# A two-layer encoder trunk: GpSimd's matrix work moved to ScalarE and VectorE, the first gather cut finer, the inverse roots of the second norm fused, filler products added on TensorE

## The chip, the cores and the metric

The kernel runs on one core of one Trainium2 chip. The metric is the device time of one execution in microseconds (us). The engines of the core are TensorE (PE in the rows, PEld its weight loads), VectorE (DVE), ScalarE (ACT), GpSimd (POOL) and SyncE (SP), whose queue issues almost all transfers. A "q" behind a name (SPq, DVEq, PEq, POOLq) is that engine's sequencer.

## The reference, cut to what matters

Everything is float32: 256 tokens of width 1024, two layers. A layer is a mixing half and an expert half.

```python
h = rmsnorm(x, norm_mix_g[l])
q_c, kv_c, k_r, u, gates = split(h @ w_in[l])
y_attn = mla_branch(q_c, kv_c, k_r, ...)       # low-rank attention, 8 heads, block-causal mask
y_ssm  = s5_branch(u, ...)                     # 32 groups x 64 complex states, scan over positions
x = x + (sigmoid(gates[0]) * y_attn + sigmoid(gates[1]) * y_ssm) @ w_out[l]
h = rmsnorm(x, norm_ffn_g[l])
x = x + hier_moe(h, ...)                       # 32 experts of width 256, two of them per token
# in s5_branch: b_bar = (lam_bar - 1) / lam * b;  bu = u b_bar;  states = scan(lam_bar, bu);  y = Re(states c) + d u
```

## The kernel before

**The state-space branch.** The 2048 complex states lie in 16 tiles of 128 partitions. The recurrence is turned into a real one: VectorE multiplies the inputs by a table of cosines and sines (a "turn" of each state by position), runs two real scans, and turns the result back. One step `tile(j)` is `table(j)` (L1320 to L1323: 256 positions out of two tables of 16, kept in `turn_tab`), the modulation (L1331 to L1335), the scans (L1339) and `turn_back(j)` (L1347, L1348). The inputs `bu` come from TensorE's `inputs(k)` (L1850, two tiles each) through ScalarE's `bu_out(k)` (L807); the outputs go into TensorE's `outputs(m)` (L1867, four tiles each), and VectorE's `skip(m)` (L1359) reads what `outputs(m)` made.

**What GpSimd does.** `build_turns` makes `turn_tab` by doubling: 2, 4, 8, then 16 entries. In layer 0 the last doubling (k = 3, n = 8) waits for `row_scales_ready`, and VectorE waits for the whole table (`turns_built`) ahead of its second `u_out` (L1237). Then `ssm_outputs(l)` makes the output matrices `cT`: four products of 128x512 (L727) of the loaded `craw` with the factors in `ssm_par`, and three sums (L733). TensorE's `outputs` and ScalarE's `gate` (through `ssm_c_sbuf`) wait for them. For layer 1 the table is built in the middle of layer 0, the matrices at the start of layer 1.

**Order.** Each engine runs its own list, written out by hand, with semaphores in between; nothing is reordered at run time except by these waits. VectorE's list in the mixing half is the 16 tiles with `u_out`, `lora_scale` (the inverse roots of the low-rank norms), `qk_norm`, `row_max`, `row_sum`, `skip` and `gelu` set in between. `rsqrt` is an inverse square root by VectorE: a shift on the integer bits and three rounds of three steps each.

**The expert half.** After the output projection TensorE multiplies the normed tokens by the router (L2021), adds the residual into banks 4 to 7 (`residual`, L2049), and waits for VectorE's top-2 choice (`routes_ready`). It counts ranks (L2058 to L2060); from the ranks VectorE makes 0/1 matrices (`pick`, L1540); TensorE multiplies these with the tokens (`gather`, L2066). Experts go four at a time ("quads"): `gather`, `gate_up` (L2080), `turn`, `down`, `scatter`. Of the first quad, chunks 0 to 5 of 8 are gathered at once, the last two in the middle of `gate_up_quad(0)`; VectorE copies chunks 0 to 3 out (`gathered_out`, L1551), ScalarE chunks 4 to 7 (L1024).

**Transfers.** SP issues the weights in a fixed order, each after a wait for the slot that it overwrites. Slots of the mixing weights and of the experts share memory, so that the third expert load of a layer (`load_gate_up(2)`) waits for the last slot of the output projection (`A_OUT + 1`, freed at L2041), the fifth down load for `residual_taken` and for the second `pick`, and `load_gate_up(3)` for the first half of `gate_up_quad(0)`.

Of the kernel before, what the change touches and what calls it, by code (L numbers as in the profile page):

```python
# [26 lines left out]
ALU = mybir.AluOpType  # L27
# [102 lines left out]
def build(nc, t, out):  # L130
    ctx = ExitStack()
    with ctx:
# [58 lines left out]
        c_loaded = of_layer("c_loaded", 16)  # L191
        squares = of_layer("squares", 2)
# [68 lines left out]
        gathered_lo_psum = of_layer("gathered_lo_psum", 8)  # L261
        gathered_hi_psum = of_layer("gathered_hi_psum", 8)
        gathered_lo = of_layer("gathered_lo", 8)
# [409 lines left out]
        def _(pool):  # L673
# [24 lines left out]
            def build_turns(l, tmp):  # L698
# [22 lines left out]
            def ssm_outputs(l):  # L721

                pool.wait_ge(c_loaded, upto(l, c_loaded, 16))
                f_re, f_im, less_re, less_im = (bc(ssm_par[:, l, i, :], 2, 2 * GRP) for i in (1, 2, 3, 4))
                c_re, c_im = craw[:, 0, :, :], craw[:, 1, :, :]
                for i, (c, f) in enumerate(((c_re, f_re), (c_im, f_im), (c_re, less_im), (c_im, less_re))):
                    pool.tensor_tensor(cprod[:, i, :, :], c, f, ALU.mult).then_inc(pool_chain, done.add())  # L727
                pool.wait_ge(pool_chain, done.n)
                if l:
                    pool.wait_ge(down_free[3], l * B_USES[3])  # L730
                planes = [cT[:, i, :, :].rearrange("p m (q s) -> p (m q) s", s=2 * GRP) for i in range(3)]
                for dst, first, second, op in ((0, 0, 1, ALU.subtract), (1, 1, 0, ALU.subtract), (2, 2, 3, ALU.add)):
                    pool.tensor_tensor(planes[dst], cprod[:, first, :, :], cprod[:, second, :, :], op).then_inc(ssm_c_sbuf, 1)  # L733

# [15 lines left out]
        def _(act):  # L750
# [33 lines left out]
            for l in range(DEPTH):  # L784
# [133 lines left out]
                if l:  # L918
                    bu_out(0)
                    bu_out(1)  # L920
                    qkv_out(0)
                    bu_out(2)
                    qkv_out(1)
                else:
                    bu_out(0)
                    bu_out(1)
                    qkv_out(0)
                    bu_out(2)
                    qkv_out(1)
# [151 lines left out]
        def _(dve):  # L1081
# [130 lines left out]
            for l in range(DEPTH):  # L1212
# [178 lines left out]
                if l:  # L1391
                    lora_scale()
# [951 lines left out]
```

## Time and profile before

| what | value |
|---|---|
| time, median of 3 runs | 876.74 us (876.57 to 877.95) |
| profiled execution: its time, its span | 877.48 us, 875.6 us |
| busy share of PE, DVE, ACT, POOL | 88%, 45%, 22%, 5% |
| mixing half, layer 0 and layer 1 | about 5 to 240 us, 441 to 668 us |
| expert half, layer 0 and layer 1 | about 240 to 441 us, 668 to 873 us |
| moved from memory | 257.87 MB, 296 GB/s over the span |

The shares are means over stages with different limits. In the mixing half of layer 0 VectorE is above 90% busy from 30 to 160 us, and the transfers have pauses; in the expert halves VectorE is below 30%, and the transfers run without a pause at about 425 GB/s.

### The profile page before, as it was taken

To read this page: it belongs to the slowest core of one execution; us is meant where nothing else is said; L and a number is where in the kernel's file an instruction comes from. 1 tells how busy PE (TensorE), PEld (TensorE's weight loads), DVE (VectorE), ACT (ScalarE), POOL (GpSimd) and SP (SyncE) were. 2 spreads that over 40 slices of the span, in tenths; PEclk is the share of its full clock that TensorE was granted. 3 is DMA by queue.
4 is the path that set the end of the run, shared out by engine and by line. 5 is a ranking of instruction groups with operands and counts; after the bars stand their busy time and mean duration, and the time that the engine had idled before them with its cause. 6 is when DMAs were issued, how large, how long until landed. Compare 5 with 4: busy or idle time off the path is not lost.

```text
span 875.6 us, 10291 instructions
## 1 busy us (share of the span) xinstructions
PE 771.3 (88%) x4048; PEld 381.6 (44%) x4048; DVE 393.1 (45%) x923; ACT 193.0 (22%) x477; POOL 41.5 (5%) x94
## 2 busy tenths in 40 slices
PE   6998989999989997587789999999999899877676
PEld 5554444544545443133265444545445444333222
DVE  5999999522242111011159999991315211111101
ACT  4133334411221111000031342443014111110001
POOL 4400000500000000000030000000000000000000
PEclk9999999999999999899999999999999999998999
DMA  9644121397699999999982442224795999999996
GB/s 341 244 192 188 31 94 72 107 393 312 253 376 424 427 426 424 427 427 423 424 329 97 192 193 97 97 96 182 302 418 214 405 426 427 425 426 428 427 424 250
DMA packets 26916, 259.64 MB, mean 297 GB/s; under 512 B 3312, under 2 KB 3568, under 8 KB 7152
## 3 DMA queue, kind: packets, MB, share of 16 engines
q1 hardware_dynamic: 26576, 258.85, 72.1%
q8 instruction: 35, 0.57, 0.3%
q10 hardware_dynamic: 288, 0.08, 0.1%
q14 instruction: 17, 0.14, 0.0%
HBM read 257.87 MB, written 1.05 MB: 296 GB/s over the span
## 4 chain that ended last, share of the span: by engine, by line
PE 38%; DVE 29%; DMA 26%; issue 5%; ACT 2%; POOL 0%; SPq 0%; DVEq 0%; POOLq 0%
DMA ringA<-in_w_gate_up 9%; DMA arena<-in_w_gate_up 8%; PE psum L2080 8%; PE psum L2001 6%; PE psum L1668 6%; DMA arena<-in_w_down_end 5%; DVE arena L1320 4%; PE psum L2066 4%; DMA ringA<-in_w_mixing 3%; DVE arena L1339 3%; PE psum L1885 3%; DVE arena L1331 3%; PE psum L2096 2%; DVE arena L1332 2%; DVE ringB L1348 2%
## 5 line engine op out<-in xcount | busy, mean ns | idle before, releaser
L1833 PE MATMUL psum<-ringA,hT 128*128 128x512 f32 x256 | 113.1, 595 | 0.5 <-issue 0.5
L2080 PE MATMUL psum<-ringA,arena 128*32 128x512 f32 x640 | 81.4, 648 | 29.7 <-DMA ringA<-in_w_gate_up 24.6
L1577 DVE SCALAR_TENSOR_TENSOR arena<-arena,psum 128x256 f32<-128x256 f32 x16 | 6.7, 421 | 177.2 <-ACT arena L1031 177.2
L1668 PE MATMUL psum<-ringA,arena 128*128 128x512 f32 (+1 forms) x176 | 72.5, 568 | 2.8 <-ACT arena L896 1.4
L1833 PEld LDWEIGHTS psum<-ringA,hT 128*128 128x128 f32 x256 | 47.7, 191 | 57.0 <-issue 57.0
L2066 PEld LDWEIGHTS psum<-arena 128*128 128x128 f32 x512 | 59.3, 194 | 22.0 <-issue 22.0
L2066 PE MATMUL psum<-arena 128*128 128x128 f32 x512 | 62.3, 280 | 5.2 <-issue 4.0
L2080 PE MATMUL psum<-arena 128*32 128x512 f32 x384 | 48.0, 630 | 19.4 <-DMA arena<-in_w_gate_up 16.0
L2080 PEld LDWEIGHTS psum<-ringA,arena 128*32 128x32 f32 x640 | 21.9, 114 | 85.8 <-issue 61.2
L2001 PE MATMUL psum<-ringA,hT 128*128 128x512 f32 x128 | 57.2, 598 | 1.7 <-ACT hT L984 1.2
L2105 PE MATMUL psum<-arena 128*128 128x512 f32 x112 | 50.5, 594 | 1.9 <-DVE arena L1589 1.9
L1668 PEld LDWEIGHTS psum<-ringA,arena 128*128 128x128 f32 x176 | 32.8, 190 | 40.1 <-issue 31.2
L1589 DVE COPY arena<-psum 128x512 f32<-128x512 f32 x14 | 9.7, 692 | 81.1 <-PEq L2161 81.1
L1320 DVE TENSOR_TENSOR arena<-turn_tab 128x512 f32<-128x512 f32 x64 | 43.0, 714 | 0.1
L1031 ACT ACTIVATE arena<-psum 128x256 f32<-128x256 f32 x16 | 6.1, 383 | 161.6 <-PEq L2136 161.6
L1339 DVE TENSOR_TENSOR_SCAN arena<-ssm_par,arena 128x256 f32<-128x256 f32 x64 | 40.8, 680 | 1.1
L1703 PE MATMUL psum<-hT,ringA 128*128 128x256 f32 x128 | 32.2, 409 | 9.7 <-DMA ringA<-in_w_mixing 7.3
L1668 PE MATMUL psum<-ringA,hT 128*128 128x512 f32 (+1 forms) x128 | 37.2, 449 | 0.3 <-issue 0.3
L2001 PEld LDWEIGHTS psum<-ringA,hT 128*128 128x128 f32 x128 | 23.6, 190 | 30.0 <-issue 29.0
L2080 PEld LDWEIGHTS psum<-arena 128*32 128x32 f32 x384 | 12.3, 113 | 51.3 <-issue 32.4
L1024 ACT ACTIVATE arena<-psum,given 128x128 f32<-128x128 f32 x64 | 18.2, 368 | 71.7 <-PE psum L2066 71.7
L1039 ACT ACTIVATE arena<-psum 128x512 f32<-128x512 f32 x16 | 9.6, 598 | 105.3 <-PEq L2161 97.2
(253 smaller groups left out, 1006.3 us busy)
## 6 DMA issues: line engine op xcount, KB each, us to landing
ringA<-in_w_gate_up SPq DMA_DIRECT2D x40, 2048.0 KB, 22.2
arena<-in_w_gate_up SPq DMA_DIRECT2D x24, 2048.0 KB, 21.7
ringA<-in_w_mixing SPq DMA_DIRECT2D x42, 1024.0 KB, 7.2
ringB<-in_w_down SPq DMA_DIRECT2D x10, 2048.0 KB, 20.1
arena<-in_w_down SPq DMA_DIRECT2D x6, 2048.0 KB, 24.5
ssm_w<-in_w_down SPq DMA_DIRECT2D x6, 1024.0 KB, 28.9
hT<-in_w_down SPq DMA_DIRECT2D x6, 1024.0 KB, 27.1
x<-in_w_down SPq DMA_DIRECT2D x4, 1024.0 KB, 18.9
```

What stands on the lines that cost most here:

```text
L1024: last = act.activation(gathered[:, c, :], bank(3, (c - 4) * P, (c - 3) * P), ACT.Copy, scale=g_ffn[:, c:c + 1])
L1320: TTN(dst.rearrange("p i (a b) -> p i a b", b=16), a, b, ALU.mult).then_inc(dve_chain, done.add())
L1331: TTN(mulc, bu[:, j % BU, :, :], cos, ALU.mult).then_inc(dve_chain, done.add())
L1339: dve.tensor_tensor_scan(state[:, i, :], decay, driven[:, i, :], 0.0, ALU.mult, ALU.add).then_inc(dve_chain, done.add())
L1668: last = mm(dst, lhs(c), rhs(c), start=c == 0, stop=c == n - 1, **kw)
L1703: last = mm(bank(U_BANKS[m], 0, SEQ), w[:, c, m * P:(m + 1) * P], hT[:, c, :], start=c == 0, stop=c == KC - 1)
L1833: last = mm(bank(4 + g % 2), hT[:, c, tt * P:(tt + 1) * P], w[:, c, :], start=c == 0, stop=c == KC - 1)
L1885: last = mm(bank(b + i), uT[:, c, tt * P:(tt + 1) * P], w[:, c, i * 512:(i + 1) * 512], start=c == 0, stop=c == CH_T - 1)
L2001: last = mm(bank(b + g), hT[:, c, tt * P:(tt + 1) * P], w[:, c, :], start=c == 0, stop=c == KC - 1)
L2066: last = mm(bank(2 + c // 4, (c % 4) * P, (c % 4 + 1) * P), xg[:, tt, c, :], picked_slots[:, par, tt, :], start=tt == 0, stop=tt == TT - 1)
L2080: last = mm(psum[e * SLOT:(e + 1) * SLOT, par, :], gathered[:, n, e * SLOT:(e + 1) * SLOT], half[:, e, :, c, :], start=n == 0, stop=n == K ...
L2105: last = mm(bank(4 + 2 * tt + i), selT[:, par, tt * P:(tt + 1) * P], down[:, i * 512:(i + 1) * 512], start=False, stop=signal is not None)
```

## The change

1. The last doubling of the table for layer 0 goes from GpSimd to VectorE (`last_turns`, six instructions of 128x256 ahead of `scale_row`); GpSimd skips it and signals `turns_built` after the doubling before.
2. `ssm_outputs` leaves GpSimd. ScalarE makes the products, 32 instructions of 128x2x32 per layer (`factor_c`: those of 4 tiles behind `bu_out(0)`, those of 12 behind `bu_out(1)`); VectorE makes the three combinations behind the third tile. In layer 0 `lora_scale` now comes behind `tile(4)`, as in layer 1.
3. `rsqrt` of a single column (the second norm's, `row_scale`) takes two steps a round instead of three.
4. The first quad is gathered in two halves of four chunks: chunks 0 and 1 into bank 0, 2 and 3 into bank 2, with a copy of its own for each pair; the second half stands between the two halves of the first `gate_up`.
5. TensorE multiplies two constants into bank 3, four products ahead of its wait for `routes_ready` and two behind the rank products (`stay_busy`).

```diff
 (build_turns, GpSimd)
                     if l == 0 and k == 3:
-                        pool.wait_ge(row_scales_ready, upto(l, row_scales_ready, TT))
+                        continue
...
 (GpSimd)
-            def ssm_outputs(l):
...
-            pool.wait_ge(first_factors_ready, 2)
             for l in range(DEPTH):
-                ssm_outputs(l)
...
 (ScalarE)
+                def factor_c(tiles):
+                    act.wait_ge(c_loaded, upto(l, c_loaded, 16))
+                    act.wait_ge(first_factors_ready, 2)
+                    for j in tiles:
+                        for i in range(2):
+                            act.activation(cprod[:, 2 * i:2 * i + 2, j, :], craw[:, :, j, :], ACT.Copy,
+                                           scale=ssm_par[:, l, 1 + i, j:j + 1]).then_inc(c_factored, 1)
+                bu_out(0)
+                factor_c(range(STILES // 4))
+                bu_out(1)
+                factor_c(range(STILES // 4, STILES))
+                qkv_out(0)
...
 (rsqrt, VectorE)
+                    if w == 1:
+                        STT(out=a, in0=y, scalar=v, in1=y, op0=ALU.mult, op1=ALU.mult)...
+                    else:
                         TTN(a, y, y, ALU.mult)...
                         TTN(a, a, v, ALU.mult)...
...
 (VectorE)
+                def last_turns():
+                    dve.wait_ge(turns_built, 1)
...
+                    for i, (a, b) in enumerate(((0, 0), (1, 1), (0, 1), (1, 0))):
+                        TTN(part[i], old[a], base[b], ALU.mult)...
+                    TTN(turn_tab[:, :, 0, :, n:2 * n], part[0], part[1], ALU.subtract)...
+                    TTN(turn_tab[:, :, 1, :, n:2 * n], part[2], part[3], ALU.add)...
+                if l == 0:
+                    last_turns()
                 dve.wait_ge(scale_row_psum, upto(l, scale_row_psum, 1))
...
+                def ssm_outputs():
+                    dve.wait_ge(c_factored, upto(l, c_factored, 2 * STILES))
...
+                    TTN(planes[0], re_re, im_im, ALU.subtract)...
+                    TTN(planes[1], im_im, re_re, ALU.subtract)...
+                    STT(out=planes[2], in0=re_im, scalar=-1.0, in1=im_re, op0=ALU.mult, op1=ALU.subtract)...
...
-                    lora_scale()
+                ssm_outputs()
                 tile(3)
                 tile(4)
-                if l:
-                    lora_scale()
+                lora_scale()
...
 (TensorE)
+                stay_busy(4)
                 pe.wait_ge(routes_ready, upto(l, routes_ready, 1))
...
+                stay_busy(2)
...
+                def first_gather(chunks):
+                    for c in chunks:
+                        for tt in range(TT):
+                            last = mm(bank(0 if c < 2 else 2 + c // 4, ...), xg[:, tt, c, :], picked_slots[:, 0, tt, :], ...)
+                        if c in (1, 3):
+                            last.then_inc(gathered_lo_psum, 1)
...
 (gate_up_quad)
                         for h in range(2):
+                            if p == 0 and half == 0 and h == 1:
+                                first_gather(range(KC // 2, KC))
+                                pe.wait_ge(gathered_lo, upto(l, gathered_lo, 2))
```

**First place: VectorE at the start of layer 0**, from the row scales (`diag`, from `ident` and `norm`) to the first modulation. Before:

```order
L1232 TENSOR_SCALAR arena<-ident,norm 128x128 x2
L1240 COPY arena<-psum 128x256
L1237 TENSOR_TENSOR arena<-psum,arena 128x256 x2
L1320 TENSOR_TENSOR arena<-turn_tab 128x512 x2
L1322 TENSOR_TENSOR arena<-arena 128x256
L1323 TENSOR_TENSOR arena<-arena 128x256
L1331 TENSOR_TENSOR arena<-arena 128x512
```

And now, where the lines have other numbers:

```order
L1224 TENSOR_SCALAR arena<-ident,norm 128x128 x2
L1240 TENSOR_TENSOR arena<-turn_tab,cossin 128x256 x4
L1242 TENSOR_TENSOR turn_tab<-arena 128x2x16x8
L1243 TENSOR_TENSOR turn_tab<-arena 128x2x16x8
L1249 COPY arena<-psum 128x256
L1229 TENSOR_TENSOR arena<-psum,arena 128x256 x2
L1329 TENSOR_TENSOR arena<-turn_tab 128x512 x2
```

Six instructions (L1240 to L1243 of the new file) stand ahead of the copy of the scale row and the two `u_out`.

**Second place: ScalarE in the mixing half of layer 0**, from the last `first_hT` (it fills `hT`) to the second `qkv_out`. Before:

```order
L777 ACTIVATE hT<-arena,given 128x256 x4
L807 ACTIVATE arena<-psum 128x512 x4
L813 ACTIVATE arena<-psum,norm 128x512
L814 ACTIVATE arena<-psum,norm 128x160
L807 ACTIVATE arena<-psum 128x512 x2
L813 ACTIVATE arena<-psum,norm 128x512
```

Now:

```order
L762 ACTIVATE hT<-arena,given 128x256 x4
L792 ACTIVATE arena<-psum 128x512 x2
L909 ACTIVATE arena<-arena,ssm_par 128x2x32 x8
L792 ACTIVATE arena<-psum 128x512 x2
L909 ACTIVATE arena<-arena,ssm_par 128x2x32 x24
L798 ACTIVATE arena<-psum,norm 128x512
L799 ACTIVATE arena<-psum,norm 128x160
```

The 32 products stand between the first `bu_out` and the first `qkv_out`, 8 ahead of the second `bu_out` and 24 behind it.

**Third place: TensorE in the first quad**, from the last rank product (with `ones`) to the second gather. Before:

```order
L2060 MATMUL psum<-arena,ones 128x64
L2066 MATMUL psum<-arena 128x128 x12
L2080 MATMUL psum<-arena 32x512 x16
L2066 MATMUL psum<-arena 128x128 x4
L2080 MATMUL psum<-ringA,arena 32x512 x16
L2066 MATMUL psum<-arena 128x128 x16
```

Now:

```order
L2093 MATMUL psum<-arena,ones 128x64
L2085 MATMUL psum<-ones,ident 128x128 x2
L2149 MATMUL psum<-arena 128x128 x8
L2114 MATMUL psum<-arena 32x512 x8
L2149 MATMUL psum<-arena 128x128 x8
L2114 MATMUL psum<-arena 32x512 x8
L2114 MATMUL psum<-ringA,arena 32x512 x16
L2100 MATMUL psum<-arena 128x128 x16
```

The first gather is 8 products long instead of 12, and the second part of 8 stands in the middle of the first `gate_up`, not behind it. (The trace shows each of these float32 products as two MATMUL records.)

## Rows read from the trace of the kernel before

**Rows 1.** The page: the chain that ended last, share of the span by engine.
```profile
PE 38%; DVE 29%; DMA 26%; issue 5%; ACT 2%; POOL 0%; SPq 0%; DVEq 0%; POOLq 0%
```

**Rows 2.** Busy time by stretch; the last columns: TensorE's clock, transfers' share, GB/s.
```profile
230.00:240.00 10.00, 9.89 (x44) 5.68 (x42) 3.28 (x16) 4.92 (x11) 0.00 (x0) 1.00 0.14 57
250.00:260.00 10.00, 8.77 (x81) 4.33 (x83) 1.63 (x6) 1.14 (x4) 0.00 (x0) 1.00 0.97 383
260.00:270.00 10.00, 8.66 (x84) 5.12 (x73) 2.63 (x6) 1.80 (x6) 0.00 (x0) 1.00 1.01 429
```

**Rows 3.** Timeline of VectorE, layer 0: start us, busy us, instruction, [idle before <-releaser].
```profile
18.20 0.48 DVE L1232 TENSOR_SCALAR arena<-ident,norm 128x128 f32<-128x128 f32 x2
22.80 0.43 DVE L1237 TENSOR_TENSOR arena<-psum,arena 128x256 f32<-128x256 f32 x1 [2.44 <-POOLq L737]
23.14 2.13 DVE L1320 TENSOR_TENSOR arena<-turn_tab 128x512 f32<-128x512 f32 x2
36.80 1.28 DVE L1320 TENSOR_TENSOR arena<-turn_tab 128x512 f32<-128x512 f32 x2
43.56 1.29 DVE L1320 TENSOR_TENSOR arena<-turn_tab 128x512 f32<-128x512 f32 x2
```

**Rows 4.** Timeline of GpSimd, layer 0: the four products of the output matrices.
```profile
23.31 5.24 POOL L727 TENSOR_TENSOR arena<-arena,ssm_par 128x512 f32<-128x512 f32 x4 [0.63 <-POOL turn_tab L718]
```

**Rows 5.** Timeline of ScalarE, layer 0: scaled copies, and its pause ahead of `qkv_out`.
```profile
16.06 1.69 ACT L777 ACTIVATE hT<-arena,given 128x256 f32<-128x256 f32 x4
36.55 0.69 ACT L813 ACTIVATE arena<-psum,norm 128x512 f32<-128x512 f32 x1 [8.19 <-PE psum L1668]
```

**Rows 6.** TensorE's waits, both layers: who, for whom, us in total, times, longest.
```profile
PE psum L1867 <- DVE ringB L1348: 3.6, 2, 2.9
PE psum L1801 <- ACT arena L880: 2.6, 3, 0.9
PE psum L1668 <- ACT arena L896: 1.4, 2, 0.7
PE psum L1775 <- DVEq L1291: 0.8, 1, 0.8
```

**Rows 7.** Timeline of TensorE, layer 0: `inputs(0)` and `outputs(1)`.
```profile
21.10 1.13 PE L1850 MATMUL psum<-arena,ssm_w 32*128 32x256 f32 x8
87.63 3.62 PE L1867 MATMUL psum<-ringB,ssm_w 128*32 128x256 f32 x32 [2.93 <-DVE ringB L1348]
```

**Rows 8.** Timeline of VectorE and TensorE, layer 1.
```profile
452.91 2.25 DVE L1320 TENSOR_TENSOR arena<-turn_tab 128x512 f32<-128x512 f32 x2
464.46 0.42 DVE L1237 TENSOR_TENSOR arena<-psum,arena 128x256 f32<-128x256 f32 x1
498.65 1.93 PE L1867 MATMUL psum<-ringB,ssm_w 128*32 128x256 f32 x32 [0.26 <-issue]
501.72 0.47 DVE L1359 SCALAR_TENSOR_TENSOR arena<-arena,dskip,psum 128x256 f32<-128x256 f32 x1
```

**Rows 9.** VectorE's groups by shape: one step of `rsqrt` on one column.
```profile
L1101 DVE TENSOR_TENSOR norm<-norm 128x1 f32<-128x1 f32 x12 | 1.9, 159 | 0.4
```

**Rows 10.** Timeline of TensorE and of SP's queue, routing and first quad of layer 0.
```profile
247.40 0.44 PE L2058 MATMUL psum<-arena,before 128*128 128x64 f32 x2 [1.05 <-DVE arena L1521]
248.90 2.92 PE L2066 MATMUL psum<-arena 128*128 128x128 f32 x24 [0.62 <-DVE arena L1540]
250.21 0.33 SPq L617 DMA_DIRECT2D arena<-in_w_down  x1
253.73 2.04 SPq L560 DMA_DIRECT2D arena<-in_w_gate_up  x2
257.70 3.64 PE L2080 MATMUL psum<-ringA,arena 128*32 128x512 f32 x32 [1.23 <-ACT arena L1024]
```

**Rows 11.** Timeline of TensorE: the residual products ahead of the routing, layers 0 and 1.
```profile
242.67 3.68 PE L2049 MATMUL psum<-x,ident 128*128 128x512 f32 x8
...
671.01 5.38 PE L2049 MATMUL psum<-x,ident 128*128 128x512 f32 x8
```

More of the change, by code:

```diff
@@ L719, in build_turns @@
                     pool.wait_ge(pool_chain, done.n)
-            def ssm_outputs(l):
[L723 to L728, printed above, removed]
-                if l:
[L730 to L733, printed above, removed]
             pool.wait_ge(first_theta_turned, 2)
@@ L916, in gelu @@
                     act.activation(gtmp, garg, ACT.Tanh, scale=0.044715 * math.sqrt(2.0 / math.pi)).then_inc(gelu_tanh, 1)
[L918 to L929, printed above, removed]
+                def factor_c(tiles):
[10 more added lines that the diff above has]
+                qkv_out(0)
+                bu_out(2)
+                qkv_out(1)
                 lora_norm()
@@ L1237, in u_out @@
                     TTN(uT[:, m, :], bank(U_BANKS[m], 0, SEQ), scale_row, ALU.mult).then_inc(u_sbuf, 1)
+                def last_turns():
+                    dve.wait_ge(turns_built, 1)
+                    n = 8
+                    part = [turn_tmp[0][:, i, 0:2 * STILES * n].rearrange("p (h j n) -> p h j n", h=2, j=STILES) for i in range(4)]
+                    old = [turn_tab[:, :, i, :, 0:n] for i in range(2)]
+                    base = [bc(cossin[:, i, 0:BASES * DEPTH * STILES].rearrange("p (h b l j) -> p h b l j", h=2, b=BASES // 2, l=DEPTH)[:, :, 3, 0, :], 3, n)
+                            for i in range(2)]
+                    for i, (a, b) in enumerate(((0, 0), (1, 1), (0, 1), (1, 0))):
+                        TTN(part[i], old[a], base[b], ALU.mult).then_inc(dve_chain, done.add())
+                    dve.wait_ge(dve_chain, done.n)
+                    TTN(turn_tab[:, :, 0, :, n:2 * n], part[0], part[1], ALU.subtract).then_inc(dve_chain, done.add())
+                    TTN(turn_tab[:, :, 1, :, n:2 * n], part[2], part[3], ALU.add).then_inc(dve_chain, done.add())
+                    dve.wait_ge(dve_chain, done.n)
+                if l == 0:
+                    last_turns()
                 dve.wait_ge(scale_row_psum, upto(l, scale_row_psum, 1))
@@ L1359, in skip @@
                     STT(out=y, in0=y, scalar=dskip[:, l, m:m + 1], in1=bank(2, 0, SEQ), op0=ALU.mult, op1=ALU.add).then_inc(y_ready, 1)
+                def ssm_outputs():
+                    dve.wait_ge(c_factored, upto(l, c_factored, 2 * STILES))
+                    if l:
+                        dve.wait_ge(down_free[3], l * B_USES[3])
+                    re_re, im_re, re_im, im_im = (cprod[:, i, :, :] for i in range(4))
+                    planes = [cT[:, i, :, :].rearrange("p m (q s) -> p (m q) s", s=2 * GRP) for i in range(3)]
+                    TTN(planes[0], re_re, im_im, ALU.subtract).then_inc(ssm_c_sbuf, 1)
+                    TTN(planes[1], im_im, re_re, ALU.subtract).then_inc(ssm_c_sbuf, 1)
+                    STT(out=planes[2], in0=re_im, scalar=-1.0, in1=im_re, op0=ALU.mult, op1=ALU.subtract).then_inc(ssm_c_sbuf, 1)
                 def gelu_cube(m):
@@ L2053, in _, with stay_busy @@
                 pe.drain().then_inc(residual_taken, 1)
+                def stay_busy(n):
+                    for _ in range(n):
+                        mm(bank(3, 0, P), ident[:, :], ones[:, :], start=True, stop=True)
+                stay_busy(4)
                 pe.wait_ge(routes_ready, upto(l, routes_ready, 1))
```

38 lines of the change are left out of this document (25 added, 13 removed).

## The prediction

> **What bounds the kernel now.** I read the chain that ended last first [rows 1]: TensorE, VectorE and the transfers share it, in stages that follow one another. In the mixing half of layer 0 the chain runs along VectorE, tile after tile, from 23 to 155 us; then along TensorE to the end of the output projection; in the expert halves TensorE at first, the transfers at the end. So a microsecond counts where that stage's bound wins it. Two readings decide this case. First, the transfers by stretch [rows 2]: they stand nearly still from 231 to 240 us (share 0.14 in that row), because the next load waits for the last slot of the output projection; from then on they run at 429 GB/s without a pause to the next layer's first weights. So the end of an expert half is the start of this stream plus its bytes: what the mixing half wins moves the start and is kept, and what TensorE wins inside the expert half counts only where the stream has a hole. The row of 250 to 260 shows 383 GB/s against 429: 10 x (1 - 383/429) = 1.1 us of hole. Second, TensorE's waits [rows 6]: in both mixing halves it waits for VectorE's states (L1867) 3.6 us, for the table of keys (L1775) 0.8, and for ScalarE behind VectorE's softmax steps (L1801, L1668) 4.0. It is nearly full, so a faster VectorE can be passed on only as far as TensorE has such waits to give.
>
> **Tile 0, and the last doubling.** VectorE's first tile in layer 0 starts at 23.14, the second at 36.80; a steady tile lasts 43.56 - 36.80 = 6.76 us [rows 3]. Between the first two lie two copies of u at 0.34 (22.80 to 23.14), so the first took 13.0 us, 6.2 too long. GpSimd's products run just then (from 23.31, 5.24 us for four [rows 4]), and the same pair of instructions takes 2.13 instead of 1.28 [rows 3]. With GpSimd idle I take 6.76. The start moves too: the row scales end at 18.68 [rows 3], then VectorE waited for GpSimd's table. Now six instructions of 256 columns come first. Each is like the one at 22.80 (0.43), with 0.34 between starts: 6 x 0.34 and two completion waits of about 0.1 make 2.2, to 20.9; the scale row and two copies of u take it to 22.0. That is 1.1 earlier (0.6 if nothing overlaps: 9 x 0.43 from 18.68 is 22.55). Lead after tile 0: 6.2 + 1.1 = 7.3 us.
>
> **The matrices on VectorE.** Three instructions of 512 columns, each half of the pair of 1.28 [rows 3]: 1.9 us, paid in each layer. The lead is then 7.3 - 1.9 = 5.4 us. That `lora_scale` moves behind the fifth tile costs nothing: its reader on ScalarE comes later.
>
> **The products on ScalarE.** 32 copies of 64 elements. The nearest row is four scaled copies of 256 at 1.69, so 0.42 each [rows 5]; 64 elements are bounded by zero and by that. I take half, 0.21. The 24 behind `bu_out(1)` are then 5 us in a pause of 8.19 ahead of `qkv_out` [rows 5]; even at 0.42 (10 us, from about 29) they end at 39, before VectorE has done three tiles (22.0 + 0.7 + 3 x 6.76 = 43). Cost nothing; without the pause, TensorE's gates would wait for `qkv_out`. The Trainium skill (ScalarE: Activation LUTs, Rules for kernel authors) speaks against this edit: multiplications belong on VectorE, and an ACTIVATE with a pointer operand is to be budgeted at about 0.3 us plus 0.83 ns an element. By it I estimate 0.35 us each, 8.5 for the 24, and the same sum.
>
> **What TensorE passes on in layer 0.** `u_out(0)` now ends near 21.8, so `inputs(0)`, at 21.10 before [rows 7], starts some 0.75 later, and TensorE's list behind it with it. Then `outputs(1)`: it waited 2.93 for VectorE and took 3.62 [rows 7] where a group of the same shape takes 1.93 [rows 8], the sign of the lower of TensorE's two clock levels after the wait. With the states early the wait goes, and the 1.7 with it: 2.93 + 1.7 - 0.75 = 3.9. The 0.8 ahead of `qk_turn` and the rest of the L1867 row, 3.6 - 2.9 = 0.7, go next: 5.4, as much as VectorE's lead. Behind that both run with VectorE again. Gain **5.4** (from 3.9, if TensorE gives only the first, to 6).
>
> **Layer 1.** Tile 0 takes 464.46 - 452.91 = 11.55 us [rows 8], 4.8 over the steady 6.7; less 1.9 is a lead of 2.9. But here TensorE is later: `outputs(0)` ends at 498.65 + 1.93 = 500.58, and `skip(0)`, which reads it, stood at 501.72 [rows 8]. VectorE will wait there, and 1.1 us of lead is left. TensorE's list up to the softmax has no VectorE wait to give; it has one of 0.9 (L1801) and one of 0.7 (L1668) [rows 6]. Gain **1.1** (0.9 to 1.6).
>
> **Routing, fillers, first quad.** The fused root saves three steps of 0.16 [rows 9], with their waits about 0.6, on the way to `routes_ready`. But the four filler products stand between the residual, which ends at 242.67 + 3.68 = 246.35 [rows 11], and the ranks, which started at 247.40 after a wait of 1.05 [rows 10]. Each filler is two records of 2.92/24 = 0.12 [rows 10], so 1.0 us: ranks at about 247.4 again. The root's gain is taken by the fillers: 0. The two behind the ranks take 0.5 of a pause of 0.62 [rows 10]: 0. The first gather is 16 records instead of 24, 1.95 instead of 2.92, so the first half of `gate_up` and the load behind it (issued at 253.73 [rows 10]) come 1.0 earlier; the second half, behind the other 16 records, 1.0 later, when 2 MB are still queued. The wait of 1.23 ahead of the second `gate_up` [rows 10] goes, inside TensorE's slack. So the hole shrinks by up to 1.0; the load at 250.21 still waits for `pick`. I take **0.8** in layer 0. In layer 1 the residual took 5.38 [rows 11], at the lower clock for part of it, and the ranks followed at once: the fillers there push the ranks back by up to 1.0. I take **0.6**, between -0.2 and 1.1.
>
> What the fillers do to the clock is the open point. In layer 1 it had fallen while the residual ran, ahead of the fillers, so by the row they come too late and the sum stays. The Trainium skill (TensorE: Matmul & The Clock Gate, The HAM clock gate) says that the array is throttled by default and activity releases it; by it the fillers would hold the upper level, and the sum would be 1.7 us (5.38 - 3.68) larger.
>
> **Sum.** 5.4 + 1.1 + 0.8 + 0.6 = 7.9 us. The profiled execution took 877.48 (span 875.6 and 1.9 around it): 869.6. It lies 0.74 above the median of the runs, 876.74, from which the same sum gives **868.8**.
>
> **Rivals.**
> *TensorE keeps the lead (0.20).* If it has no more to give in layer 0 than at `outputs(1)`, the gain there is 3.9: in all 6.4, 870.3. For: it is full from 10 to 85 us. Against: the waits of 0.8 and 0.7 behind it.
> *Holes and clock (0.12).* The holes vanish (1.1 in each layer), layer 1 passes on 1.6, and the upper clock holds in its routing (1.7), as the rule on activity would have it: 5.4 + 1.6 + 2.2 + 1.7 = 10.9, 865.8. Against: the fillers come behind the residual.
> *Fillers late (0.08).* They push the ranks and the second `pick` by 1.0 in each layer, and the holes grow by as much: 5.4 + 1.1 - 2.0 = 4.5, 872.2. For: in layer 1 the ranks have no wait to hide them.
> *ScalarE is late: slower (0.03).* VectorE comes to the matrices at 43; all of its lead of 5.4 is gone when the last product comes after 48.4. ScalarE starts near 24 and has 1.1 us of `bu_out` between: (48.4 - 25)/32 = 0.73 us each is the point. At 0.85 layer 0 loses 4 us, in all 880. Against: 0.42 for four times the elements.
> *The change does not free VectorE: slower (0.02).* If tile 0 were slow for another reason, the matrices' 1.9 would be paid for 1.1: 878. Against: the slow pair coincides with GpSimd's work in both layers.
> *Forecast:* 0.55, with 867.0 to 870.2 as its own range.
>
> **Numbers.** Leaving out the two slower cases and the far halves of the second and third rivals, the range is 865.5 to 872.0. Within 0.2% (1.75 us, about what a measurement of this kernel can tell from no change) lies hardly a case: faster 0.95, same 0.01, slower 0.04.
>
> **What will show it.** Right: tile 0 lasts 6.8 us in both layers, and starts near 22.0 in layer 0; `outputs(1)` of layer 0 has no wait and lasts 1.93; from there to the end of the mixing half everything is 5.4 earlier; in layer 1 VectorE waits for TensorE at `skip(0)`; the transfers' hole at the first quad is smaller; ranks start at once behind the fillers. Wrong: a wait of VectorE for the products; `outputs(1)` or `qk_turn` late by TensorE's own work; ranks later than `routes_ready` by more than 0.5; a clock level in a tail of the expert halves, where TensorE waits for the last loads, that differs from before.

## The result and the profile after

The changed kernel took 873.34 us (median of 22 runs, 871.33 to 876.26); the kernel before, on the same chip, 877.16 (22 runs). The ratio is 0.996, 95% interval 0.9951 to 0.9969: faster by 3.8 us by the medians, by 2.7 to 4.3 by the interval. The prediction was 868.8 us with a range of 865.5 to 872.0, so the direction was right and half of the gain is missing. The profiled execution took 873.32 us, its span is 871.6.

In the chain that ended last (answers to [rows 1]) VectorE's share fell from 29 to 23%, and TensorE's rose from 38 to 43. VectorE's timeline in layer 0 (answers to [rows 3]):

```profile
18.60 1.42 DVE L1240 TENSOR_TENSOR arena<-turn_tab,cossin 128x256 f32<-128x256 f32 x4
20.05 0.42 DVE L1242 TENSOR_TENSOR turn_tab<-arena 128x256 f32<-128x256 f32 x1
...
21.98 1.28 DVE L1329 TENSOR_TENSOR arena<-turn_tab 128x512 f32<-128x512 f32 x2
28.73 0.75 DVE L1229 TENSOR_TENSOR arena<-psum,arena 128x256 f32<-128x256 f32 x2
...
43.22 0.68 DVE L1377 TENSOR_TENSOR ssm_w<-arena 128x512 f32<-128x512 f32 x1
```

The first tile starts at 21.98 (forecast 22.0) and lasts 28.73 - 21.98 = 6.75 us (forecast 6.76; 13.0 before). ScalarE's timeline in the same stretch (answers to [rows 5]):

```profile
23.92 2.01 ACT L909 ACTIVATE arena<-arena,ssm_par 128x64 f32<-128x64 f32 x8
28.93 5.82 ACT L909 ACTIVATE arena<-arena,ssm_par 128x64 f32<-128x64 f32 x24
37.23 0.69 ACT L798 ACTIVATE arena<-psum,norm 128x512 f32<-128x512 f32 x1 [2.48 <-PE psum L1695]
```

A product takes 5.82 / 24 = 0.24 us; the last ends at 34.75, VectorE reads them at 43.22, and ScalarE still waits 2.48 us ahead of `qkv_out`. TensorE's timeline, `inputs(0)`, `outputs(1)`, residual, first filler, ranks and second `gate_up` of layer 0 (answers to [rows 7, 10, 11]):

```profile
21.79 1.13 PE L1877 MATMUL psum<-arena,ssm_w 32*128 32x256 f32 x8 [0.60 <-DVE arena L1229]
85.75 1.93 PE L1894 MATMUL psum<-ringB,ssm_w 128*32 128x256 f32 x32 [0.36 <-issue]
237.01 3.68 PE L2076 MATMUL psum<-x,ident 128*128 128x512 f32 x8
240.77 1.15 PE L2085 MATMUL psum<-ones,ident 128*128 128x128 f32 x8
241.76 0.33 PE L2091 MATMUL psum<-arena,before 128*128 128x64 f32 x2
250.68 3.62 PE L2114 MATMUL psum<-ringA,arena 128*32 128x512 f32 x32
```

`outputs(1)` has lost its wait and its slow clock, and the residual comes at 237.01 instead of 242.67: 5.66 us earlier (forecast 5.4). The second `gate_up` comes 257.70 - 250.68 = 7.02 earlier. So far all times are as forecast, or better.

**Where the lead goes.** TensorE's timeline at the start of layer 1, first the kernel before (transposes of x, the first products with the weights of u, the spread of the row scales):

```profile
441.47 1.95 PE L1686 MATMUL psum<-ident,x 128*128 128x128 f32 x16
443.61 1.13 PE L1703 MATMUL psum<-hT,ringA 128*128 128x256 f32 x4 [0.19 <-DMA ringA<-in_w_mixing]
447.04 4.58 PE L1703 MATMUL psum<-hT,ringA 128*128 128x256 f32 x20 [2.31 <-issue]
451.46 0.61 PE L1713 MATMUL psum<-arena,ones 128*128 128x128 f32 x4
```

and the changed kernel:

```profile
437.14 1.04 PE L1713 MATMUL psum<-ident,x 128*128 128x128 f32 x8
442.86 1.97 PE L1713 MATMUL psum<-ident,x 128*128 128x128 f32 x8 [4.67 <-issue]
444.62 6.66 PE L1730 MATMUL psum<-hT,ringA 128*128 128x256 f32 x24
451.11 0.61 PE L1740 MATMUL psum<-arena,ones 128*128 128x128 f32 x4
```

The first transposes are 4.33 us earlier, the spread of the scales only 0.35. Between them TensorE stands still for 4.67 us with nothing to wait for ("issue"), where it stood 2.31 before, and behind the pause its clock is at the lower level: eight transposes take 1.97 instead of 1.04, and the granted clock from 442.8 to 451.0 is 0.73. The transfers in that pause (438.3 to 442.8), by queue: packets, MB, share of the engines:

```profile
q1 hardware_dynamic: 329, 1.81, 98.6%
q8 instruction: 1, 0.02, 1.5%
q14 instruction: 1, 0.01, 0.5%
```

Two instruction packets travel in it, one of 16 KB on q8 and one of 8 KB on q14. Over the whole execution q8 moves 0.57 MB and q14 0.14, and TensorE has by far the most instructions (2 x 4072 records; VectorE has 925), so q8 is taken for TensorE's. The packet on q8 starts at 440.36 and lasts 1.09 us; TensorE goes on at 442.86. Earlier by place, in us, profiled executions (the third and fourth kernel are experiments below):

| place | changed against before | e1 against e4 (no pause in either) |
|---|---|---|
| residual, layer 0 | 242.67 - 237.01 = 5.66 | 242.58 - 236.96 = 5.62 |
| second `gate_up`, layer 0 | 257.70 - 250.68 = 7.02 | 257.62 - 250.64 = 6.98 |
| first transposes, layer 1 | 441.47 - 437.14 = 4.33 | 443.90 - 437.87 = 6.03 |
| copy of the scale row, layer 1 | 452.11 - 451.76 = 0.35 | 451.60 - 445.57 = 6.03 |
| residual, layer 1 | 671.01 - 669.65 = 1.36 | 671.97 - 663.51 = 8.46 |
| second `gate_up`, layer 1 | 686.77 - 683.33 = 3.44 | 687.01 - 677.19 = 9.82 |
| span | 875.6 - 871.6 = 4.0 | 874.9 - 865.5 = 9.4 |

Two profiled executions are compared in each column. e4's is 1.46 us slower than its median (876.61 against 875.15) and e1's 0.27 faster (867.25 against 867.52), so 1.7 of the 9.4 us in the last row are scatter.

Layer 1 then wins about what was forecast: VectorE waits for TensorE at `skip(0)`, and the residual is 1.36 earlier, with the upper clock. The first tile there lasts 459.89 - 452.56 = 7.33 us, not 6.8, as VectorE waits 0.60 for ScalarE's `bu_out`. Two lines of VectorE, then one of TensorE:

```profile
455.24 0.69 DVE L1340 TENSOR_TENSOR arena<-arena 128x512 f32<-128x512 f32 x1 [0.60 <-ACT arena L792]
...
500.35 0.48 DVE L1368 SCALAR_TENSOR_TENSOR arena<-arena,dskip,psum 128x256 f32<-128x256 f32 x1 [1.31 <-PE psum L1894]
...
669.65 3.68 PE L2076 MATMUL psum<-x,ident 128*128 128x512 f32 x8
```

### The profile page after: what moved, and what is told of

It is laid out like the page before. It is cut to its first block, busy times and chain, and to the rows that moved or that the text cites. A ratio compares the mean times of both kernels' runs of the same rounds, so it can differ in the third digit from the quotient of the medians.

```text
span 871.6 us, 10390 instructions
## 1 busy us (share of the span) xinstructions
PE 771.6 (89%) x4072; PEld 381.6 (44%) x4072; DVE 386.6 (44%) x925; ACT 208.4 (24%) x541; POOL 18.5 (2%) x74
## 3 DMA queue, kind: packets, MB, share of 16 engines
HBM read 257.87 MB, written 1.05 MB: 297 GB/s over the span
## 4 chain that ended last, share of the span: by engine, by line
PE 43%; DMA 26%; DVE 23%; issue 5%; SPq 1%; ACT 1%; DVEq 0%
DMA arena<-in_w_gate_up 17%; DMA ringB<-in_w_down_end 9%; PE psum L1695 9%; PE psum L2114 7%; PE psum L2028 6%; DVE arena L1329 3%; PE psum L1912 3%; PE psum L2100 3%; PE psum L2130 2%; DVE arena L1348 2%; DVE arena L1340 2%; PE psum L1730 2%; DVE arena L1341 2%; PE psum L1860 2%; PE psum L2139 2%
## 5 line engine op out<-in xcount | busy, mean ns | idle before, releaser
L2114 PE MATMUL psum<-ringA,arena 128*32 128x512 f32 x640 | 83.7, 662 | 24.6 <-DMA ringA<-in_w_gate_up 22.0
L2114 PE MATMUL psum<-arena 128*32 128x512 f32 x384 | 50.7, 656 | 22.4 <-DMA arena<-in_w_gate_up 19.7
L2100 PEld LDWEIGHTS psum<-arena 128*128 128x128 f32 x448 | 51.3, 192 | 18.6 <-issue 18.6
L2100 PE MATMUL psum<-arena 128*128 128x128 f32 x448 | 53.6, 278 | 4.0 <-issue 4.0
L1329 DVE TENSOR_TENSOR arena<-turn_tab 128x512 f32<-128x512 f32 x64 | 41.1, 684 | 0.1
```

The lines of the kernel that those rows point to most:

```text
L1329: TTN(dst.rearrange("p i (a b) -> p i a b", b=16), a, b, ALU.mult).then_inc(dve_chain, done.add())
L2100: last = mm(bank(2 + c // 4, (c % 4) * P, (c % 4 + 1) * P), xg[:, tt, c, :], picked_slots[:, par, tt, :], start=tt == 0, stop=tt == TT - 1)
L2114: last = mm(psum[e * SLOT:(e + 1) * SLOT, par, :], gathered[:, n, e * SLOT:(e + 1) * SLOT], half[:, e, :, c, :], start=n == 0, stop=n == K ...
```

## The experiments

At the end of each layer TensorE's list has a loop for experts with more tokens than their slots hold, under `pe.If(many > 0)` (L2313). On these inputs it is jumped over. Counted in instructions (a float32 product is two weight loads and two products in the trace, so four; a transpose two; a wait one), the changed kernel ran 16 behind the jump and then paused; the kernel before ran 16 x 2 + 1 + 2 x 4 = 41. The difference, 25, is what the change adds to TensorE's list of layer 0: six fillers of four, and one wait. Each experiment was timed beside the kernel before on the same chip; there were three chips, on which the kernel before took 876.64 us (e1 to e4), 876.52 (e5 to e8) and 876.90 (e9 to e11).

**e1, e2 and e4: only the code that never runs.** e1 is the changed kernel and e4 the kernel before, each with this edit, which leaves out half of the `gate_up` that an overfull expert of layer 0 would need; e2 is the changed kernel with six products added there instead:

```diff
 (in the loop that is jumped over, TensorE)
-                    for k in range(2):
+                    for k in range(2 if l else 1):
                         gate_up(1 + k, k * KC // 2, 0)
```

> The changed kernel; only TensorE's code for overflowing experts in layer 0 is shorter: the loop that is jumped over on these inputs leaves out one of its two sets of gate_up products (16 products, 64 instructions, never run here). Nothing that is executed changes. Theory 1, TensorE waits for its own code: behind the jump at the end of layer 0 it ran 16 instructions (8 transposes) and then stood still for 4.67 us in the changed kernel, 41 instructions (16 transposes and 2 products) and then 2.31 us in the kernel before; the two differ by 25 instructions, just what the change adds to TensorE's list ahead of the jump. In both the stall ends 5.6 to 5.7 us behind the jump, and an instruction packet of 16 KB lies ahead of its end. Then the end of the resident code now comes 80 instructions behind the jump's target, some 7 us of work, more than 5.7: the stall is gone, the copy of the scale row (451.76) comes some 6 us earlier, and the time falls by 5 to 7 us to 866 to 868. Theory 2, it waits for data, or for the weight stream to let something through: nothing that is executed has changed, so the stall stays, 873.3. Theory 3, the stall goes but layer 1 is held by its weights: less than 2 us, 871.5 to 873.

Measured: 867.52 us (6 runs), ratio 0.9896 (0.9876 to 0.9915). TensorE at the start of layer 1:

```profile
437.87 1.95 PE L1713 MATMUL psum<-ident,x 128*128 128x128 f32 x16
439.66 5.43 PE L1730 MATMUL psum<-hT,ringA 128*128 128x256 f32 x24
```

No pause, and the upper clock (24 records in 5.43 us instead of 6.66; granted clock 1.00 from 437.8 to 445.0).

> The changed kernel; only the jumped-over loop of layer 0 on TensorE is longer, by 6 products (24 instructions, never run here). Theory 1: the end of the resident code now lies 8 instructions ahead of the jump's target, so the pause comes ahead of the first transpose of layer 1 and nothing runs under it: 5.7 us instead of 1.04 of work and 4.67 of pause, so 1 us slower than the changed kernel, 874.3; nothing else moves. Theory 2: no difference, the pause stays behind the eighth transpose.

Measured: 874.24 us (12 runs), ratio 0.9977 (0.9965 to 0.9988). The pause now comes ahead of the first transpose:

```profile
441.72 3.68 PE L1713 MATMUL psum<-ident,x 128*128 128x128 f32 x16 [5.29 <-issue]
```

> The kernel before, with the same 64 never-run instructions left out of the jumped-over loop of layer 0. Theory 1: its pause of 2.31 us behind the fourth record of the u projection goes, and layer 1 starts when its first weights land (443.61 in the trace of before): 2.2 us earlier, 875.0 against 877.2. Theory 2: no difference, 877.2. If both kernels gain the same few us, alignment is not what distinguishes them, and the changed kernel lost its lead elsewhere.

Measured: 875.15 us (12 runs), ratio 0.998 (0.9968 to 0.9991), and no pause:

```profile
443.90 1.94 PE L1686 MATMUL psum<-ident,x 128*128 128x128 f32 x16
445.69 5.43 PE L1703 MATMUL psum<-hT,ringA 128*128 128x256 f32 x24
```

Three times nothing changed but code that is never executed; e1 gained 6 us and e4 1.5, as theory 1 said, and the pause stood where it said in all three. (The 0.9 us between e2 and the changed kernel are within the intervals of the two; what tells there is the place of the pause.) Theories 2 and 3 fall.

**e3: no fillers.** `stay_busy(4)` and `stay_busy(2)` are taken out of the changed kernel.

> The changed kernel without the six filler products in each layer (24 instructions of TensorE in a layer). Theory 1: the end of the resident code falls where it fell in the kernel before, 40 instructions behind the jump: 16 transposes and 2 products run first, the pause is 2.3 instead of 4.7 us, and the clock has less reason to fall: 870 to 871. By the prediction's own term the fillers cost and give nothing: 873.3. If the fillers are what kept the upper clock in layer 1's residual (3.68 instead of 5.38 us), that is 1.7 us lost: 875 without theory 1, 872 with it, and the residual of layer 1 lasts 5.4 again.

Measured: 870.16 us (6 runs), ratio 0.9919 (0.9901 to 0.9937).

```profile
435.56 1.94 PE L1713 MATMUL psum<-ident,x 128*128 128x128 f32 x16
437.34 0.86 PE L1730 MATMUL psum<-hT,ringA 128*128 128x256 f32 x3
441.00 6.38 PE L1730 MATMUL psum<-hT,ringA 128*128 128x256 f32 x21 [2.80 <-issue]
```

The pause is back near where it was before the change, one record earlier (three records of the u projection, not four), as the one added wait has it. The fillers' 24 instructions cost 3 us by where they push the code, not by what they do.

**e6: what the fillers do by themselves.** e3 with the edit of e1.

> The changed kernel without the six filler products, and with the shortened jumped-over loop, so that no code pause covers the answer (the end of the resident code lies 104 instructions behind the target). Fillers cost a little: without them the ranks start 0.66 us behind the residual instead of 1.07, so 0.4 earlier in each layer: 866.7 to 867.5 against 867.5 with them. Fillers keep the clock up: without them the residual of a layer lasts 5.4 us instead of 3.68 at least once, 869 or more. Fillers do nothing: 867.5.

Measured: 866.66 us (5 runs), ratio 0.9883 (0.9867 to 0.9898). TensorE in layer 1:

```profile
661.23 3.68 PE L2076 MATMUL psum<-x,ident 128*128 128x512 f32 x8
665.56 0.43 PE L2085 MATMUL psum<-arena,before 128*128 128x64 f32 x2 [0.66 <-DVE arena L1540]
```

The residual keeps the upper clock without fillers, and the ranks follow 0.65 us behind it, not 1.07. The fillers are a small cost at most: the time is the same within the scatter (ratio 0.9883 against 0.9896 in e1). The profiled executions leave room for about a us: TensorE is through layer 0 at 436.2 to 438.0 in the four with fillers (e1, e2, e5 and the changed kernel) and at 434.8 to 435.9 in the five without that have its mixing part (e3, e6, e7, e9, e10), although the residual starts at 236.8 to 237.1 in all nine. No run separates this from scatter.

**e7: the mixing part alone.** Items 1 and 2 of the change on the kernel before, with the edit of e1.

> The kernel before with the first two items of the change alone (the last table stage on VectorE; the matrices by ScalarE and VectorE), and the shortened jumped-over loop. By the terms of the prediction the mixing halves give 5.4 and 1.1 of 7.9: 875.15 (the kernel before with the shortened loop) - 6.5 = 868.7, and the routing and the first quad the remaining 1.2 to the 867.5 of the whole change. If the finer gather and the roots carry more than was forecast: 869.5 to 870.5. If the layer 0 lead of 5.66 at the end of the mixing half is lost in the expert half without the better first quad: 871 or more.

Measured: 867.43 us (5 runs), ratio 0.9884 (0.9868 to 0.99): all of what the whole change gives (867.52, ratio 0.9896), so fused roots, finer gather and fillers together give nothing that can be measured; the interval reaches 1.4 us either way. TensorE, second `gate_up` of layer 0 and residual of layer 1:

```profile
252.17 3.64 PE L2096 MATMUL psum<-ringA,arena 128*32 128x512 f32 x32 [1.23 <-ACT arena L1013]
...
661.73 5.38 PE L2065 MATMUL psum<-x,ident 128*128 128x512 f32 x8
```

The second `gate_up` is 1.5 us later than in the changed kernel (250.68), and the residual of layer 1 has the lower clock, but layer 1 starts no later (transposes at 435.73 against 437.87 in e1 and 435.59 in e6).

**e8: where GpSimd's work falls.** The kernel before with the edit of e1, and one wait more on GpSimd:

```diff
                 pool.wait_ge(c_loaded, upto(l, c_loaded, 16))
+                pool.wait_ge(u_sbuf, upto(l, u_sbuf, 4))
```

> The kernel before with the shortened jumped-over loop, and one wait more on GpSimd: the matrices start behind the fourth scaling of u, when VectorE has done two tiles. Theory, the two engines hinder each other: the first tile of layer 0 lasts 6.8 us instead of 13.0, and the tiles beside GpSimd's work, the third and fourth, last together about 6 us longer than 13.5; the time is that of the kernel before with the shortened loop, 875.2 within 0.6. Rival, the first tile is slow by itself: it stays at 13 us, no later tile gets longer, 875.2 too. Second rival, only the first tile's kind of work is hindered because the table is new: the first tile falls to 6.8 and nothing else gets longer, some 5 us faster, 870.

Measured: 876.22 us (10 runs), ratio 0.9995 (0.9984 to 1.0006), somewhat above what was expected. VectorE and GpSimd in layer 0:

```profile
23.24 1.28 DVE L1321 TENSOR_TENSOR arena<-turn_tab 128x512 f32<-128x512 f32 x2
30.66 2.13 DVE L1321 TENSOR_TENSOR arena<-turn_tab 128x512 f32<-128x512 f32 x2
43.67 1.29 DVE L1321 TENSOR_TENSOR arena<-turn_tab 128x512 f32<-128x512 f32 x2
```

```profile
30.92 5.16 POOL L728 TENSOR_TENSOR arena<-arena,ssm_par 128x512 f32<-128x512 f32 x4 [8.13 <-DVE arena L1238]
```

The fourth scaling of u stands ahead of the second tile, not behind it, so GpSimd fell on the second tile: that one now takes 43.67 - 30.66 = 13.0 us, and the first 30.00 - 23.24 = 6.8. In layer 1 the slow tile is the third (478.72 - 465.72 = 13.0), and the first takes 7.33. The slow tile goes with GpSimd's work, which is what the prediction's first term rested on.

**e11: the table alone.** Item 1 on the kernel before, with the edit of e1; the matrices stay on GpSimd.

> The kernel before with the first item alone (the last table stage of layer 0 on VectorE; the matrices stay on GpSimd), and the shortened jumped-over loop. The forecast gave it 1.1 of the 7.9, provided that GpSimd's products hinder VectorE as long as before: the first tile starts at 22.0 instead of 23.1, but GpSimd, now free, starts its products earlier, by some 3 us. Theory: what is won is then 1.1 and whatever of GpSimd's work falls on the six table instructions or on nothing; VectorE's list up to the second tile is 1 to 3 us shorter, and 874.0 to 872.2 against 875.15. Rival: VectorE's table instructions are hindered as much as the first tile was, and nothing is won: 875 or more.

Measured: 881.36 us (11 runs, 876.29 to 884.98), ratio 1.0047 (1.0025 to 1.0069): slower than before, and 6 us above e4. The rival's "875 or more" holds the number, but neither theory had a loss. GpSimd, VectorE and TensorE in layer 0:

```profile
18.97 5.18 POOL L727 TENSOR_TENSOR arena<-arena,ssm_par 128x512 f32<-128x512 f32 x4 [3.60 <-DMA arena<-in_c]
```

```profile
19.91 1.15 DVE L1250 TENSOR_TENSOR turn_tab<-arena 128x256 f32<-128x256 f32 x1
20.98 1.26 DVE L1251 TENSOR_TENSOR turn_tab<-arena 128x256 f32<-128x256 f32 x1
...
53.45 0.17 DVE L1089 TENSOR_SCALAR norm<-norm 128x4 f32<-128x4 f32 x1 [5.03 <-ACT arena L820]
```

```profile
23.22 1.13 PE L1867 MATMUL psum<-arena,ssm_w 32*128 32x256 f32 x8 [2.19 <-DVE arena L1237]
24.28 5.41 PE L1720 MATMUL psum<-hT,ringA 128*128 128x256 f32 x16
```

GpSimd starts its products at 18.97, not at 23.31, and they fall on the last two of VectorE's table instructions, which take 1.15 and 1.26 us instead of 0.42. The scalings of u follow later, so TensorE starts `inputs(0)` at 23.22 (21.10 before), and the 16 records behind it take 5.41 us instead of 3.72 (granted clock 0.70 from 24.2 to 29.8, 1.00 before): its list is then 3.8 us late. ScalarE's sums of squares hang on TensorE's projections, and VectorE, which came to `lora_scale` at 48.4, waited 5.03 us for them; in the kernel before it passed there at 50.63 without a wait. `lora_scale` had stood behind the third tile; item 2 moves it behind the fifth. This move is the part of the change that was costed at nothing. How much of the loss is TensorE's lateness and how much the wait stays open, and the traced execution (879.10) is one of the faster ones.

**e5, e9 and e10: all of the work, code moved.** Increments of a semaphore that nobody reads are put into TensorE's list of layer 0, behind products of 0.4 us and more, three behind each of 65 products in e9 and e10, two behind each of 60 in e5:

```diff
                 for c in range(n):
                     last = mm(dst, lhs(c), rhs(c), start=c == 0, stop=c == n - 1, **kw)
+                    if next(spare, None) is not None:
+                        for _ in range(3):
+                            pe.sem_inc(held, 1)
```

> The changed kernel with all of its work, and 120 instructions more in TensorE's list of layer 0 (increments of a semaphore that nobody waits for, two behind each of the first 60 products of the wide projections, which take 0.4 us and more each). Theory 1, with code fetched in pieces of 16 KB, 256 instructions of 64 bytes: the end of the resident code moves from 16 instructions behind the jump's target to 16 - 120 + 256 = 152; no pause, the copy of the scale row of layer 1 near 445.6 as with the shortened loop, and the same time, 867.5. If the pieces have another size, the pause stays somewhere ahead of the scale row and the time is 870 to 874. If the increments cost TensorE time (0.05 each would be 6 us), layer 0 shows it and the gain is eaten.

Measured: 869.91 us (6 runs), ratio 0.9922 (0.9908 to 0.9937). The pause behind the transposes is gone, but one of 1.60 stands ahead of them:

```profile
437.77 1.97 PE L1718 MATMUL psum<-ident,x 128*128 128x128 f32 x16 [1.60 <-issue]
```

By theory 1, with 120 more instructions the jump stands some 35 behind the start of a piece of code, and the piece with its target had been asked for only then. The trace has that packet of 16 KB at 435.18, 1 us before TensorE was through layer 0 (436.17). In all five executions with a pause TensorE goes on 2.5 to 2.7 us behind the start of such a packet: 440.36 to 442.86 (changed), 444.37 to 447.04 (before), 439.19 to 441.72 (e2), 438.43 to 441.00 (e3), 435.18 to 437.77 (e5). In e1 a packet starts at 440.88, 3.0 us behind the first transpose, and TensorE still has work. The scale row is copied at 445.40, as in e1; why the median lies 2.4 above e1's stays open.

> All of the work kept: the changed kernel without the filler products, and 195 increments of an unread semaphore in TensorE's list of layer 0, three behind each of 65 wide products. The end of the resident code lies 40 - 195 + 256 = 101 instructions behind the jump's target, and the jump itself 87 instructions behind the start of its piece instead of 35 as in the padded kernel that stood still for 1.60 us ahead of the first transpose: by theory 1 neither pause is left, the copy of layer 1's scale row comes at 443 to 445.6, and the time is that of the same kernel with the shortened loop, 866.7 within 0.8. If the increments themselves cost time (the padded kernel's median was 2.4 above the shortened one's, of which its trace shows 1.0 in the span): 869 or more.

Measured: 865.97 us (4 runs, 865.1 to 866.61), ratio 0.9872 (0.9849 to 0.9894).

```profile
434.92 1.94 PE L1718 MATMUL psum<-ident,x 128*128 128x128 f32 x16
436.70 5.43 PE L1735 MATMUL psum<-hT,ringA 128*128 128x256 f32 x24
```

No pause of either kind. This kernel leaves out only the fillers, and beats both the changed kernel and the kernel before, the latter by 1.06 to 1.51%.

> All of the work kept: the kernel before with the first two items of the change, and the same 195 increments in TensorE's list of layer 0; the end of the resident code lies 102 instructions behind the jump's target. No pause, and the time of the same kernel with the shortened loop: 867.4 within 0.8. If the finer gather is worth what was forecast (1.4 in the two layers), it is 1 us or more slower than the kernel without fillers that has it; if not, the two are the same.

Measured: 865.94 us (4 runs), ratio 0.9874 (0.9851 to 0.9897): the same as e9. The 195 increments cost nothing that can be measured, and the finer gather and the fused roots bring nothing, within about 1 us.

## Why the prediction was wrong, step by step

**The step that failed** is this one: "So the end of an expert half is the start of this stream plus its bytes: what the mixing half wins moves the start and is kept". The transfers did keep it; they are not what layer 1 starts by. TensorE jumps over the unused loop at the end of layer 0, and 5.4 to 5.7 us behind the first instruction there (437.14 to 442.86 changed, 441.47 to 447.04 before, 435.56 to 441.00 in e3; 5.29 in e2, where nothing runs meanwhile) the code behind the resident piece is there. What lies ahead of that edge runs meanwhile: 41 instructions before, 16 in the changed kernel, all that is needed in e1, e4, e9 and e10. The change moved the edge by adding 25 instructions, and in the changed kernel that took back 4.0 of the 4.33 us of lead at the jump: 2.36 more pause, and the rest in the lower clock behind it and in the work that no longer ran ahead of it. The kernel before had the row (2.31 <- issue, inside the u projection), and the prediction read past it. The other 1.33 us, from 5.66 at the residual to 4.33 at the jump, lie within what profiled executions differ by there (see e6).

The Trainium skill (Runtime: NRT & Kernel Launch, Instruction fetch mechanics) says that code comes in blocks of 16 KiB, 256 instructions, one ahead of the one that runs, and that a taken branch whose target is not in the window of two blocks must fetch it first. e1, e2, e3 and e5 agree with it, e3 to within one instruction, and the page of the profile shows 35 instruction packets, 0.57 MB, on q8. The same section gives TensorE 128 KiB of room, which would be eight blocks. These runs show no more than two: behind a jump over about 330 instructions the block after the target's was not there.

With the pause out of both kernels, the change is worth 875.15 - 867.52 = 7.6 us; the sum was 7.9. That they lie so close is in part luck: the 1.4 us of the first quad did not come, and without the pause layer 1 gave some 1.3 more than its 1.1. Term by term:

- **Tile 0 and the doubling**: right (21.98 and 6.75), and its cause is shown by e8.
- **The matrices on VectorE**: 45.03 - 43.22 = 1.81 for a forecast of 1.9. Right.
- **ScalarE's products**: 0.24 each for a forecast of 0.21; hidden, as said. The prediction's estimate from the Trainium skill (ScalarE: Activation LUTs, Rules for kernel authors) was 0.35; the run has less.
- **`lora_scale` moved, at nothing**: it cost nothing, but the reason given, its late reader, missed the point. In the changed kernel the last sum of squares ends at 50.11 + 0.19 = 50.30 (row below), and VectorE is through the third tile and the matrices at 45.03. In its old place `lora_scale` would have waited about 5.3 us, an estimate from these two times that no run tested; e11 shows such a wait, of 5.03.

```profile
50.11 0.19 ACT L805 ACTIVATION_READ_ACCUMULATOR arena<-arena 128x1 f32 x1
```

- **Layer 0 passes on 5.4**: 5.66, but not by the waits that were named. `outputs(1)` ends 91.25 - 87.68 = 3.57 earlier (forecast 3.9). The 0.7 of the second wait for VectorE's states did not go (0.63 is left); in its place a wait for ScalarE of 1.06 inside `qk_turn` went, together with the 0.81 ahead of it. The sum came out by luck here. Before, then the changed kernel:

```profile
114.42 1.52 PE L1775 MATMUL psum<-ident,arena 128*96 128x128 f32 x12 [0.81 <-DVEq L1291]
117.00 2.94 PE L1775 MATMUL psum<-ident,arena 128*96 128x128 f32 x20 [1.06 <-ACT arena L860]
```

```profile
109.88 4.46 PE L1802 MATMUL psum<-ident,arena 128*96 128x128 f32 x32
123.21 1.93 PE L1894 MATMUL psum<-ringB,ssm_w 128*32 128x256 f32 x32 [0.63 <-DVE ringB L1357]
```

- **Layer 1 passes on 1.1**: 1.36 - 0.35 = 1.01, with the wait at `skip(0)`, as said. VectorE's lead ahead of that wait was 11.55 - 7.33 - 1.8 = 2.4, not 2.9. This term hung on the pause too: without it GpSimd's products hinder all of the first tile of layer 1 in the kernel before (13.0 us in e4, 11.55 before), and the change wins 8.46 - 6.03 = 2.43 there.
- **Roots against fillers, 0**: the ranks start 241.76 - 240.69 = 1.07 behind the residual's end, 1.05 before; without the fillers 0.65. Right.
- **First quad, 0.8 + 0.6**: mis-sized; 0 within about 1. TensorE is 1.5 us earlier at the second `gate_up`, but in e9 and e10, with and without the finer gather, the time is the same. In these halves TensorE waits 22.0 + 19.7 us for the weights of `gate_up` (changed kernel, both layers), and over the 16 us from the ranks on the transfers run at 385 GB/s in the changed kernel, 375 before, and 370 to 400 in e1, e6 and e9, so a smaller hole does not show. The second half of the load that follows is issued later by what the first gains.

SP's issues show the last point, first of the changed kernel, then of e7 (start, us, both halves of `load_gate_up(3)`):

```profile
247.09 4.16 SPq L561 DMA_DIRECT2D arena<-in_w_gate_up  x2
```

```profile
248.20 2.04 SPq L561 DMA_DIRECT2D arena<-in_w_gate_up  x2
```

The first half goes out 1.1 us earlier; the two end at 251.25 and 250.24, so the second half goes out 1.0 later.

- **The fillers and the clock**: the residual of layer 1 took 3.68 in the changed kernel, 5.38 before. The rule on activity in the Trainium skill (TensorE: Matmul & The Clock Gate, The HAM clock gate), that activity releases the throttle, is the one by which the prediction had this as its other outcome. The fillers are not the cause: e3, e4, e6, e9 and e10 have 3.68 without them, e7 5.38. What sets e7 apart stays open.

The rivals: "TensorE keeps the lead" is out by the 5.66, "Fillers late" in the size it had (the ranks come 0.4 later with fillers, not 1.0), "ScalarE is late" by the products' end at 34.75, and "The change does not free VectorE" by e8. Of "Holes and clock" the clock came, and smaller holes do not show. None of them named the jump. One of their sums does not come out: with the other terms kept, "ScalarE is late" gives 876.74 + 4 - 1.1 - 1.4 = 878.2, not 880.

## What to carry to other kernels

A pause that the profile puts down to "issue", just behind a place where the code branches, can be the engine waiting for its own code: look for the instruction packet in it, and count the instructions from the jump's target to the pause. Any edit that changes how many instructions stand ahead can then move the time by some us whatever else it does, so compare kernels with the edge of the code put out of the way, here with unused code made shorter, or with instructions that cost nothing put where the engine is busy (e9, e10). And of a step that is moved at no cost, ask what would have waited had it stayed.

## What the runs showed of the hardware that was not expected

- Code for TensorE needed 5.3 to 5.7 us from the jump until it ran; its packet of 16 KB travels for 1.1 us of that. Leaving out 64 instructions that are never executed was worth 6 us (e1).
- After a pause of 4.67 us TensorE's clock was at its lower level (eight transposes 1.97 us, 1.04 ahead of the pause; granted clock 0.73); in e1, without it, it was not (1.00).
- GpSimd's products make the instructions of VectorE beside them 1.7 to 3.5 times as long (2.13 for a pair of 1.28; in layer 1 of e4 1.49 for one of 0.42), and the delay follows the work when it is moved: 13.0 us for a tile of 6.8, at the first tile or, in e8, at the second.
- 195 semaphore increments between products of 0.4 us and more took no time that can be measured (e9 against e6: 865.97 and 866.66 us).
